# Small tables and first weights fetched inside running stages, half of the modulation moved, window projection in three rounded products

### What is the reference?

```python
silu_c, silu_cc = jax.nn.silu(c), jax.nn.silu(c_ctx)
for i in range(DEPTH):                                   # DEPTH = 2
    mod = silu_c @ ada_w[i] + ada_b[i]                   # ada_w: (2, 1024, 6144), 25 MB a layer
    mod_c = silu_cc @ ada_w[i] + ada_b[i]
    sh_m, sc_m, g_m, sh_f, sc_f, g_f = jnp.split(mod[:, None, :], 6, axis=-1)
    h, hc = modulate(x, sh_m, sc_m), modulate(xc, csh_m, csc_m)
    if kind == 0:                                        # layer 0: window attention
        y, yc = window_gqa_mixer(h, hc, win_w_in, win_w_out, win_sink, rope64, not last)
    elif kind == 1:                                      # layer 1: latent attention, 16 heads
        y, yc = mla_mixer(h, hc, mla_w_in, ..., mla_w_out, rope32, not last)
    x = layer_norm(DN_ALPHA * x + g_m * y, ln_mix_g[i], ln_mix_b[i])
    h = modulate(x, sh_f, sc_f)
    y = hier_moe(h, ...)                                 # 32 experts, top 2, 6 MB of weights each
    x = layer_norm(DN_ALPHA * x + g_f * y, ln_ffn_g[i], ln_ffn_b[i])
```

### What was edited?

Modulation of layer 1 moves from the first stage into layer 0's combination, where it gets five buffers, its first five pieces issued by ScalarE at the start and the rest by SyncE, one a tile. The tables are loaded by the stage ahead of the one that uses them (the latents' own by that stage itself). The routing stage loads the first expert's weights as soon as the order is known. The output projection asks for its weights ahead of x and the second tile. The window projection splits its operands in a rounded part and a rest (type float32r) and makes three products for each one of before; the parts of h are made in the transposition, those of the weights by ScalarE and VectorE. In latent attention the positions of projections, units, rows and value products are others, and VectorE turns both heads' queries ahead of finishing the step before.

```diff
+def load_tables(eng, sem, const_dram, const_cols, tiles):
+    for name, tile in tiles.items():
+        at, size = const_cols[name]
+        eng.dma_start(tile[:, :], const_dram[:, at:at + size]).then_inc(sem, 16)
+    return 16 * len(tiles)

 def stage_mods(...):
-                for u in range(2 * QUADS):
-                    l, quad = divmod(u, QUADS)
...
+                for n in range(QUADS * MOD_PIECES):
+                    if n >= BUFS:
+                        sp.wait_ge(used, n - BUFS + 1)
+                    load_mod_piece(io, sp, 0, n, w[n % BUFS]).then_inc(w_in[n % BUFS], 16)

 def stage_transposed(...):          # ScalarE, then VectorE
                     for k in range(0, KD // 2):
-                        last = nc.scalar.activation(hT[:, k, bass.ds((i * 2 + b) * P, P)], ps[b][:, k * P:(k + 1) * P],
+                        last = nc.scalar.activation(h[b][:, k, :], ps[b][:, k * P:(k + 1) * P],
                                                     ACT.Identity, bias=shift[:, s, k:k + 1], scale=scale1[:, s, k:k + 1])
                     last.then_inc(ps_free_a[b], 1)
+                    act.wait_ge(ps_free_a[b], i + 2)
+                    act.wait_ge(ps_free_v[b], i + 2)
+                    nc.scalar.activation(hT_hi[:, :, bass.ds((i * 2 + b) * P, P)], h[b][:, :, :], ACT.Copy).then_inc(h_rounded[b], 1)
...
+                    dve.wait_ge(h_rounded[b], i + 1)
+                    tile = bass.ds((i * 2 + b) * P, P)
+                    nc.vector.tensor_tensor(hT_lo[:, :, tile], h[b][:, :, :], hT_hi[:, :, tile], ALU.subtract).then_inc(h_split[b], 1)

 def stage_window_qkv(...):
                             for k in range(KD):
-                                last = nc.tensor.matmul(ps[n][:, 0:size], w[b][:, k, :], hT[:, k, at:at + size],
-                                                        start=(k == 0), stop=(k == KD - 1))
+                                nc.tensor.matmul(ps[n][:, 0:size], w_hi[b][:, k, :], hT_hi[:, k, at:at + size], start=(k == 0), stop=False)
+                                nc.tensor.matmul(ps[n][:, 0:size], w_hi[b][:, k, :], hT_lo[:, k, at:at + size], start=False, stop=False)
+                                last = nc.tensor.matmul(ps[n][:, 0:size], w_lo[b][:, k, :], hT_hi[:, k, at:at + size], start=False, stop=(k == KD - 1))

 def stage_latents(...):
                 sp.dma_start(w[:, :, :], io["mla_w_in"][0].rearrange("(p k) n -> p k n", k=KD)).then_inc(w_in, 16)
+                assert tables(sp, tables_in) == TABLES_IN
...
+                dve.wait_ge(tables_in, TABLES_IN)

 def stage_latent_attention(...):
-    UNIT_AT = {6: (0, 0), 8: (0, 1), 9: (0, 2), 11: (0, 3), 12: (1, 0), 14: (1, 1), 15: (1, 2), 17: (1, 3)}
-    ROWS_AT = {13: 0, 19: 1}
-    MIX_AT = {6: 0, **{2 * c + 5: c for c in range(1, 8)}}
-    TAIL_AT = {0: 8, 1: 9}
+    UNIT_AT = {6: (0, 0), 9: (0, 1), 10: (0, 2), 11: (0, 3), 13: (1, 0), 14: (1, 1), 16: (1, 2), 18: (1, 3)}
+    ROWS_AT = 13
+    MIX_AT = {5: 0, 7: 1, 8: 2, 10: 3, 11: 4, 13: 5, 14: 6, 16: 7, 18: 8}
...
                         chunk(s, i // 2, i % 2)
-                        if s and i in TAIL_AT:
-                            mix(s - 1, TAIL_AT[i])
+                        if s and i == 0:
+                            rows(s, 1)
+                        if nxt and i < 4:
+                            project_q(s + 1, i // 2, i % 2)
+                        if s and i == 0:
+                            mix(s - 1, CH - 1)
                         if s and i == DENOM_AT:
                             denominators(s - 1)
-                        if nxt and 1 <= i <= 4:
-                            project_q(s + 1, (i - 1) // 2, (i - 1) % 2)
+                        if i in MIX_AT:
+                            mix(s, MIX_AT[i])
                         if nxt and i in UNIT_AT:
                             unit(s + 1, *UNIT_AT[i])
...
                     if nxt:                                   # VectorE
                         turn(z, 0)
+                        turn(z, 1)
                     if s:
                         finish(s - 1)
                     if nxt:
-                        turn(z, 1)
+                        maximum(z, 0, 0)
                         rest_q(z, 0)
-                        maximum(z, 0, 0)
-                        rest_q(z, 1)
                         maximum(z, 0, 1)
                         maximum(z, 0, 2)
+                        rest_q(z, 1)
+                        maximum(z, 0, 3)
+                        maximum(z, 1, 0)

 def stage_project_out(...):
-                    load(0, b)
+                load_o(0, 0)
                 for n in range(2):
                     at = slice(n * BANK, (n + 1) * BANK)
                     sp.dma_start(w[:, :, at], w_out...).then_inc(w_in[n], 16)
+                load_x(0, 0)
+                load_o(0, 1)
                 ... rows of gates, shifts, scales and norms ...
+                load_x(0, 1)
...
+                wanted = tables(sp, tables_in)

 def stage_route(...):
+            def _(sp):
+                sp.wait_ge(order_ready, 1)
+                e = sp.value_load(block_info[0:1, nb + 1:nb + 2], min_val=0, max_val=NE - 1)
+                load_gate_up(sp, io, layer, e, wgu0, gu_in)
+                load_down(sp, io, layer, e, wd0, d_in)

 def stage_combine(...):             # all of it in layer 0 alone
+                    if ahead and 2 <= t < 2 + QUADS * MOD_PIECES - MOD_BUFS:
+                        n = MOD_BUFS + t - 2
+                        sp.wait_ge(mod_used, n - MOD_BUFS + 1)
+                        load_mod_piece(io, sp, 1, n, mod_w[n % MOD_BUFS]).then_inc(mod_in[n % MOD_BUFS], 16)
...
+                    for n in range(MOD_BUFS):                  # ScalarE, at its start
+                        load_mod_piece(io, act, 1, n, mod_w[n]).then_inc(mod_in[n], 16)
```

More of the change, by code:

```diff
@@ L243, in sems, with load_mod_piece, mod_products, stage_mods @@
         return [self.sem(f"{name}{i}") for i in range(n)]
[L249 to L254, removed]
+QUADS, MOD_COLS, MOD_KP, MOD_M = 3, 4 * BANK, 2, 32
+MOD_PIECES = KD // MOD_KP
+def load_mod_piece(io, eng, layer, n, tile):
+    quad, piece = divmod(n, MOD_PIECES)
+    src = io["ada_w"][layer].rearrange("(p k) n -> p k n", k=KD)
+    return eng.dma_start(tile[:, :, :], src[:, piece * MOD_KP:(piece + 1) * MOD_KP, quad * MOD_COLS:(quad + 1) * MOD_COLS])
+def mod_products(nc, n, ps, s_col, tile):
+    piece = n % MOD_PIECES
+    for kk in range(MOD_KP):
+        k = piece * MOD_KP + kk
+        for j in range(4):
+            last = nc.tensor.matmul(ps[32 * j:32 * j + MOD_M, :], s_col[:, :, k], tile[:, kk, j * BANK:(j + 1) * BANK],
+                                    start=(k == 0), stop=(k == KD - 1))
+    return last
+def stage_mods(nc, io, dr, const, s_col):
     BUFS = 6
     with Stage(nc, "mods") as st:
-        w = [st.sb(f"w{b}", [P, KP, COLS]) for b in range(BUFS)]
-        bias = st.sb("bias", [P, 2, QUADS, BANK])
+        w = [st.sb(f"w{b}", [P, MOD_KP, MOD_COLS]) for b in range(BUFS)]
+        bias = st.sb("bias", [P, QUADS, BANK])
         rows = [st.sb(f"rows{b}", [P, BANK]) for b in range(2)]
         c_col = st.sb("c_col", [P, 2, KD])
-        s_col = st.sb("s_col", [P, 2, KD])
         ps = [st.ps(f"ps{b}", [P, BANK]) for b in range(2)]
@@ L304, in _ @@
                 dve.wait_ge(bias_in, 128)
-                for u in range(2 * QUADS):
-                    l, quad = divmod(u, QUADS)
-                    dve.wait_ge(used, PIECES * (u + 1))
+                for u in range(QUADS):
+                    dve.wait_ge(used, MOD_PIECES * (u + 1))
                     if u >= 2:
@@ L317, in _, with stage_transposed @@
                 pe.wait_ge(s_ready, 1)
[L318 to L327, removed]
-                                                        start=(k == 0), stop=(k == KD - 1))
-                        last.then_inc(used, 1)
-def stage_transposed(nc, dr, const, hT, layer):
+                for n in range(QUADS * MOD_PIECES):
+                    if n % MOD_PIECES == 0 and n >= 2 * MOD_PIECES:
+                        pe.wait_ge(rows_ready, 4 * (n // MOD_PIECES - 1))
+                    pe.wait_ge(w_in[n % BUFS], 16 * (n // BUFS) + 16)
+                    mod_products(nc, n, ps[n // MOD_PIECES % 2], s_col, w[n % BUFS]).then_inc(used, 1)
+def stage_transposed(nc, dr, const, hT_hi, hT_lo, layer, tables):
     with Stage(nc, f"tr{layer}") as st:
         x = [st.sb(f"x{b}", [P, D]) for b in range(2)]
+        h = [st.sb(f"h{b}", [P, KD, P]) for b in range(2)]
         shift = st.sb("shift", [P, 2, KD])
@@ L498, in _, with round_w, copies @@
                     act.sem_inc(copied[n], 1)
-                with act.Fori(0, PAIRS) as i:
-                    for b in range(2):
[L501 to L508, removed]
+                def round_w(i, b):
+                    act.wait_ge(w_in[b], 16 * i + 16)
+                    nc.scalar.activation(w_hi[b][:, :, :], w[b][:, :, :], ACT.Copy).then_inc(w_rounded[b], 1)
```

(117 more changed lines are left out.)

156 lines of the change are left out of this document (98 added, 58 removed).

### What does the profiler show before the change?

The page is one execution under the profiler, slowest core; times in us unless marked ns, Lnnn a source line. Parts: engine busy times, 40 slices in busy tenths (PEclk is TensorE's granted clock), DMA queues, the critical chain, the costliest instruction groups (busy, mean ns, idle before and its releaser), DMA issues. The chain is left out here.

```text
span 3914.6 us, 37663 instructions
## 1 busy us (share of the span) xinstructions
PE 3189.4 (81%) x13602; PEld 1515.6 (39%) x13602; DVE 1131.1 (29%) x1745; ACT 763.8 (20%) x1332; POOL 673.8 (17%) x534
## 2 busy tenths in 40 slices
PE   3499799988838999996097888888897839999990
PEld 0255566654423333332053444444443413333330
DVE  0211244432350000002722444454442340000006
ACT  0100222221101111111223333333331101111112
POOL 0011000001110000001400344444452200000004
PEclk7699899989959999998598899999998959999995
DMA  9621232234219999984610000000004249999955
GB/s 385 252 70 55 56 104 97 79 125 158 86 38 393 365 391 386 357 335 156 216 35 18 9 11 11 11 11 11 10 6 155 91 179 387 385 380 391 371 196 191
DMA packets 180552, 681.38 MB, mean 174 GB/s; under 512 B 40944, under 2 KB 67824, under 8 KB 157648
## 3 DMA queue, kind: packets, MB, share of 16 engines
q1 hardware_dynamic: 149696, 607.60, 40.2%
q0 software_dynamic: 13104, 37.76, 2.7%
q10 hardware_dynamic: 17584, 33.77, 2.4%
HBM read 588.00 MB, written 106.27 MB: 177 GB/s over the span
## 5 line engine op out<-in xcount | busy, mean ns | idle before, releaser
L2013 PE MATMUL moe_ps_g<-moe_wgu,moe_xT 128*64 128x512 f32 x3456 | 790.7, 600 | 11.8 <-DMA moe_wgu<-in_moe_w_up 9.6
L2013 PEld LDWEIGHTS moe_ps_g<-moe_wgu,moe_xT 128*64 128x64 f32 x3456 | 240.5, 138 | 466.4 <-issue 463.4
L2036 PE MATMUL moe_ps_y<-moe_wd,moe_aT 128*64 128x512 f32 x1728 | 391.8, 595 | 1.0 <-DVE moe_aT L2147 1.0
L1190 POOL TENSOR_TENSOR mla_acc<-mla_acc,mla_probs 128x512 f32<-128x512 f32 x256 | 325.2, 1280 | 243.2 <-ACT mla_probs L1379 242.4
L1379 ACT ACTIVATE mla_probs<-mla_ps_b 128x512 f32<-128x512 f32 x320 | 189.8, 596 | 385.9 <-PE mla_ps_b L1275 376.7
L2147 DVE COPY moe_aT<-moe_ps_a 128x256 f32<-128x256 f32 x108 | 45.9, 425 | 754.5 <-PE moe_ps_a L2023 754.5
L1436 DVE TENSOR_REDUCE mla_top<-mla_ps_a 128x1 f32<-128x1280 f32 x128 | 190.9, 1491 | 180.2 <-PE mla_ps_a L1249 180.2
L1977 POOL DMA_INDIRECT moe_rows<-scratch_h,ff_tokens x55 | 54.7, 994 | 1081.8 <-PE moe_ps_x L2000 1057.2
L2036 PEld LDWEIGHTS moe_ps_y<-moe_wd,moe_aT 128*64 128x64 f32 x1728 | 119.4, 137 | 224.1 <-issue 216.4
L1249 PE MATMUL mla_ps_a<-mla_k_hi,mla_q_hi 96*128 96x512 f32 (+1 forms) x384 | 110.1, 398 | 96.9 <-DVE mla_q_raw L1418 54.8
L1282 PE MATMUL mla_ps_o<-mla_probs,mla_v_all 128*64 128x512 f32 x640 | 187.8, 669 | 0.0
(11 more groups left out here) (258 smaller groups left out, 3705.2 us busy)
## 6 DMA issues: line engine op xcount, KB each, us to landing
moe_wgu<-in_moe_w_gate SPq DMA_DIRECT2D x64, 2048.0 KB, 12.6
moe_wgu<-in_moe_w_up SPq DMA_DIRECT2D x64, 2048.0 KB, 17.5
moe_wd<-in_moe_w_down SPq DMA_DIRECT2D x64, 2048.0 KB, 13.3
mods_w<-in_ada_w SPq DMA_DIRECT2D x24, 2048.0 KB, 27.7
scratch_y<-moe_y ACTq DMA_DIRECT2D x216, 128.0 KB, 7.6
scratch_y<-wat_zeros SPq DMA_DIRECT2D x14, 1024.0 KB, 4.3
scratch_y<-wat_zeros SPq DMA_DIRECT2D x26, 512.0 KB, 2.7
out_x<-scratch_x SPq DMA_DIRECT2D x18, 512.0 KB, 4.7
```

The source lines that it names most:

```text
L1190: nc.gpsimd.tensor_tensor(sum_at[:, :], sum_at[:, :], probs[:, here, j, :], ALU.add).then_inc(added[j], 1)
L2013: last = nc.tensor.matmul(ps_g[n % 2][s * UNIT:(s + 1) * UNIT, :], xT[m % 2][:, k, at:at + UNIT], wgu[b][:, :, k, s * HALF:(s + 1) * HALF] ...
L2036: last = nc.tensor.matmul(ps_y[s * UNIT:(s + 1) * UNIT, (n % 2) * BANK:(n % 2 + 1) * BANK], aT[n % 2][:, j, s_a * UNIT:(s_a + 1) * UNIT], ...
```

### What were the times without the change?

| | |
|---|---|
| median of 3 runs | 3921.26 us (3915.81 to 3925.36) |
| profiled execution | 3916.49 us, span of the trace 3914.6 us |
| PE / DVE / ACT / POOL busy | 3189.4 (81%) / 1131.1 (29%) / 763.8 (20%) / 673.8 (17%) us |
| moved by DMA | 681.38 MB, mean 174 GB/s |
| granted TensorE clock, mean | 0.901 |

### What happened to the run time?

The edit saved 4.9% of the run time.

The changed kernel takes 3728.59 us (3727.06 to 3729.67), against 3920.17 us (3915.81 to 3925.36) for the kernel before in the same comparison: a ratio of 0.9511, 95% interval 0.9494 to 0.9527, 191.6 us less. The profiled execution took 3728.49 us, its span is 3726.6 us.

The account below looks back on a forecast made before the run. Stages follow one another behind barriers: DMA bounds the first, TensorE projections, latent attention and experts, VectorE the combination. Terms -34, -22, -62, -21, -9 and -3 us sum to -151 us, giving 3770 us, range 3728 to 3812.

Parts of the forecast that it names:

- latent attention's size: Latent attention: the new order takes away most TensorE waits and some low clock, about 4 us in 15 steps, -62 us.
- this order on VectorE as the reason: Latent attention: 41.7 us of TensorE's waits in 12 steps are for queries VectorE turns only after finishing the step before.
- Modulation: the first stage: First stage: twelve fewer modulation pieces of 2.1 MB are about 60 us less.
- the combination too cheap: Layer 0's combination: 25 MB more at some 380 GB/s, about 127 us and a short tail, +26 us.
- Window projection: right: Window projection: rounded products save 29 us, about 36 with 256-column ones; making the parts costs 14; net -22 us.
- Tables, experts, output projection: Tables loaded earlier in five places, -21 us; experts, both layers, -9 us; output projection, still waiting for broadcast rows, -3 us.
- The slower end: Strongest way to a slower kernel, in combination and latent attention, ending at 3930 us; chance of slower 0.015.
- starved gathers: Combination: the modulation pieces starve its gathers, +80 us; part of the slower case.
- units and maxima that wait on each other: Latent attention: units and maxima in the new order wait on each other, +90 us; part of the slower case.

### Why the direction was right and one term too small

**The outcome and its main cause.** The kernel went from 3920.2 to 3728.6 us, and half of that comes from latent attention: with its old order put back alone the kernel took 3823.5 us, 95 us more. The rest is modulation (32 us, with both layers' put back into the first stage the kernel took 3760.6 us), the window projection (24 us, with float32 put back 3752.4 us), and, by stage lengths in the two traces alone, since no run put these back, the tables, some 19 us in five places, the experts with their routing, 12 us, and the output projections, 5 us. I had forecast 3770 us, with a range from 3728 to 3812 us. The time lies 0.6 us inside the lower end, which is luck: the gain was 192 us and not 151, and of the 41 us that I had missed 35 us are latent attention.

**The step that failed: latent attention's size.** I read TensorE's waits of before, 65.5 us in 12 steps, so 5.5 us a step, and put down 4 us in each of 15 steps, written as 62 us though it makes 60, for what the new order takes away with some low clock. The stage lost 96.8 us, 6.4 us a step. In ten steps idle time fell by 46.7 us and busy time by 17.3 us, for the same 1581 records of products. So there are two errors in the one term. Of the idle time 86% went, where I had kept a quarter and more. And the slower products behind the waits were worth 1.7 us a step, more than I had room for. (Busy time is no exact measure of the clock: with the second head's turn alone put back it was 423.8 us for the same records, in the changed kernel 426.6 us, both at a granted clock of 1.00.) The slow stretch is seen in the kernel before (start, us, instruction):

```profile
2384.56 0.91 PE L1249 MATMUL mla_ps_a<-mla_k_hi,mla_q_hi 96*128 96x512 f32 x3 [3.47 <-DVE mla_q_raw L1418]
2385.40 1.98 PE L1282 MATMUL mla_ps_o<-mla_probs,mla_v_all 128*64 128x512 f32 x4
...
2388.76 1.08 PE L1282 MATMUL mla_ps_o<-mla_probs,mla_v_all 128*64 128x512 f32 x4
```

The four value products take 1.98 us behind the gap of 3.5 us and 1.08 us a little later: the 1.2 GHz level, and then 2.4 GHz. In the same ten steps of the changed kernel every four take 1.08 us. The Trainium skill says in "TensorE: Matmul & The Clock Gate", section "Why this matters for your kernels", to avoid long idle gaps between bursts of products, since TensorE falls back to the slower clock; this trace agrees, with 17.3 us of busy time in ten steps. But a short gap was no safe one here: with VectorE's whole list put back, the same four products took 1.98 us in three of ten steps whose longest gap was 1.3 us.

**What made the wait.** VectorE stands between two steps of TensorE: it must turn the next step's queries (rotary part, about 2.2 to 3.2 us for a head) before TensorE can score them, and it must finish the step before. In the kernel before, finishing stood between the two heads' turns:

```profile
2376.31 1.75 DVE L1418 TENSOR_TENSOR mla_q_raw<-mla_q_cos,mla_q_sin 32x512 f32<-32x512 f32 x1
2378.09 3.36 DVE L1442 RECIPROCAL mla_inv<-mla_ps_m 128x512 f32<-128x512 f32 x1
2381.49 0.69 DVE L1447 TENSOR_TENSOR mla_outs<-mla_ps_o,mla_inv 128x512 f32<-128x512 f32 x1
2382.21 0.69 DVE L1416 TENSOR_TENSOR mla_q_cos<-mla_ps_a,layer_rope_b 32x512 f32<-32x512 f32 x1
```

I had named this order on VectorE as the reason, and that is only a part of it. With the second turn alone put back behind the finish, the kernel took 3739.4 us, 11 us more, and TensorE waited 1.3 us a step for queries, not 3.4 us as in the kernel before; with VectorE's whole list put back, it took 3754.0 us, 25 us more. With the old positions on TensorE and ScalarE alone put back, it took 3780.1 us, 52 us more, and the query wait was 0.9 us a step. With both put back the wait was 3.7 us a step. It is the end of one chain: queries projected, step before finished, queries turned, first unit (group of scores). The lengths of the waits show the chain; which part of the new positions gives the room was not taken apart. By the edit, the new positions give it room (the projection begins a position earlier, and a value product stands ahead of the first unit), the new list on VectorE takes the finish out of it. Either brings the one gap of a step from over 3 us to 1.3 us or less, and with it the granted clock from 0.95 to 0.99 or 1.00. So the two don't add. From the old order, the new list alone gives 43 us (3823.5 to 3780.1) and the new positions alone 70 us (to 3754.0), but both together give 95 us. The larger part of the 52 us are waits for row maxima: 28.7 us in ten steps, against 5.8 us with the units' new positions.

**Modulation: the first stage near, in part by luck, the combination too cheap.** I had twelve pieces fewer at 60 us in the first stage (measured 59.5) and 26 us back in the combination. The 60 us do not follow from the rate beside them: twelve pieces of 2.1 MB at the stage's mean of 368 GB/s are 68 us. They came out because what went is the full middle of the stage, where it moves 417 GB/s, and 25.2 MB at that rate are 60 us. In the combination the pieces cost 31.7 us. I had counted bytes: 23 MB and 25 MB at 380 GB/s. The total was near (the stage moved 351 GB/s over 138 us), but VectorE's first work waited 32.8 us, at the end for the norm's broadcast rows, against 23.4 us before and 24.0 us with the pieces taken out again, and x came late in eight tiles, 18.8 us.

**Window projection: right.** I took the rounded product's distance, 0.23 us, from latent attention's rows and had 22 us; with float32 put back the kernel took 24 us more. The transposition paid 11.9 us for making the parts, the projection got 39.2 us shorter. The Trainium skill says in "FP8 and Floating Point Precision", section "TensorE Precision Notes", that a true float32 product takes four passes through the array; this trace agrees, in that 160 float32 products of 512 columns were 320 records of 141.7 us, 0.89 us a product, against 0.23 us from one rounded product to the next, and three rounded ones are the smaller sum.

**Tables, experts, output projection: right in size.** The two routing stages start 5.4 and 4.9 us sooner, the window projection 5.4 us (41.8 us from the transposition's start before, 36.5 us with the parts left out), window attention 2.5 us (ScalarE's gap ahead of it went from 4.58 to 2.12 us); of the 4.9 us ahead of the latents 4.1 us come back inside them, where VectorE now waits for the tables. TensorE's wait for the experts' weights, 5.0 us in layer 0, is gone, and no more was to be had, since it was busy all the time behind it and the first rows' gather still lasts (16.6 us of waiting). In layer 0 the output projection's weights came sooner (TensorE waits 4.2 us for them, not 7.7), but VectorE still needs all broadcast rows, and took up the first result 30.3 us into the stage (30.9 before), so that beside the tables this stage got no shorter (1.8 us longer); in layer 1, with fewer rows, 6.7 us were won beside the tables.

**The slower end.** I had named 80 us for starved gathers and 90 us for units and maxima that wait on each other, and put the end at 3930 us; added to 3770 us they make 3940 us. The first is there in small: VectorE's first wait grew by 9.4 us. The second went the other way: in ten steps TensorE waited 19.9 us for maxima before and 5.8 us after.

### What carries over to other kernels?

Price a wait of an engine in the middle of a stage with what follows it: here gaps of 3.5 to 3.9 us on TensorE went with 1.7 us of slower products a step, so that removing them, and most of the shorter waits, gave 6.4 us a step. When one wait ends a chain of several engines, look for every link that can be shortened; one may take most of it, and the gains of two don't add, so each has to be measured with the other absent. Work that moves from one stage to another costs there what its bottleneck then is: before moving transfers into a stage bound by VectorE, add both stages' bytes, and add the delay of the stage's own first loads behind them.

### What did the runs show of the hardware?

- In ten steps of latent attention, four value products took 1.98 us at the slower level and 1.08 us at the faster. With the whole old order put back, they took 1.98 us behind each of ten gaps of 3.5 to 3.9 us (56.7 us of waiting in all, granted clock 0.95). With gaps of at most 1.3 us the slower level was rarer, but not gone: three times with the old positions alone (37.8 us of waiting, 0.99), three times with VectorE's whole old list (22.5 us, 0.99), never with the second turn alone moved back (19.0 us, 1.00). Whether the longest gap or the sum of the gaps decides, these runs do not separate.
- VectorE's reciprocal of 128 by 512 float32 took 3.36 us, against 0.69 us for a product of the same shape.
- A VectorE subtraction of 96 by 512, float32 in and float32r out, took 0.68 us in one half of its 20 runs in ten steps of the changed kernel and 1.78 us in the other half (1.23 us on average, 0.73 us in the kernel before). Each of the slow ones had a GpSimd addition of 128 by 512 running beside it for 1.23 us, each of the fast ones for at most 0.14 us. In the kernel before one of 20 was slow (1.66 us), and only that one ran all its time beside an addition. No run changed this overlap alone, so contention between the two engines is likely and not shown.

```profile
2382.07 1.28 POOL L1260 TENSOR_TENSOR mla_acc<-mla_acc,mla_probs 128x512 f32<-128x512 f32 x1 [1.20 <-ACT mla_probs L1450]
2382.12 1.78 DVE L1497 TENSOR_TENSOR mla_q_lo<-mla_q_raw,mla_q_hi 96x512 fp32r<-96x512 f32 x1
```
